# A gated stage's third sum of weights: from VectorE to a chained pair of adding transfers

**Profile.** How to read it: one execution, slowest core, us unless ns; L and a number is a source line. 1 busy time by engine, 2 the same in 40 slices (tenths; PEclk the granted TensorE clock), 3 DMA queues, 4 the chain that set the end, 5 groups by cost and what they waited for, 6 DMA issues and landing times.

```text
span 2021.8 us, 32634 instructions
## 1 busy us (share of the span) xinstructions
PE 2004.9 (99%) x12670; PEld 1757.3 (87%) x12670; DVE 1459.2 (72%) x2427; ACT 986.8 (49%) x1607; POOL 244.3 (12%) x266
## 2 busy tenths in 40 slices
PE   9999999999999999999999999999999999999998
PEld 7999988778899988988788899988877798999887
DVE  7988833786888863587778988833667879988733
ACT  5555622354445542453454655622557754555522
POOL 0000000500000000000002122000536520122001
PEclk9999999999999999999999999999999999999999
DMA  8322233322232223321321677333256624666232
GB/s 263 120 105 105 84 102 106 133 67 84 84 105 105 100 87 99 106 105 63 95 84 69 166 186 185 101 102 112 106 138 170 165 71 136 172 183 173 86 99 70
DMA packets 90141, 236.99 MB, mean 117 GB/s; under 512 B 47728, under 2 KB 51104, under 8 KB 73616
## 3 DMA queue, kind: packets, MB, share of 16 engines
q1 hardware_dynamic: 72896, 184.04, 27.8%
q0 software_dynamic: 14768, 37.49, 8.5%
q10 hardware_dynamic: 2336, 13.52, 2.0%
HBM read 211.86 MB, written 7.38 MB: 108 GB/s over the span
## 4 chain that ended last, share of the span: by engine, by line
PE 92%; DVE 5%; POOL 1%; ACT 1%; issue 1%; DMA 0%; SPq 0%; DVEq 0%; POOLq 0%
PE ps L1285 29%; PE ps L1286 28%; PE ps L1287 28%; DVE act L2557 1%; PE ps L512 1%; PE ps L525 1%; PE ps L718 1%; PE ps L736 1%; PE ps L703 1%; DVE w_lo L1794 1%; DVE w_lo L1784 0%; PE ps L1262 0%; PE ps L1272 0%; PE ps L1307 0%; DVE g_exps L792 0%
## 5 line engine op out<-in xcount | busy, mean ns | idle before, releaser
L1794 DVE TENSOR_TENSOR w_lo<-raw,w_hi 128x2048 fp32r<-128x2048 f32 (+3 forms) x144 | 287.7, 1998 | 153.8 <-ACT w_hi L1766 145.6
L1285 PE MATMUL ps<-act,w_hi 128*128 128x512 f32 (+1 forms) x1026 | 376.2, 367 | 2.7 <-DVE w_lo L1794 1.6
L1286 PE MATMUL ps<-act,w_hi 128*128 128x512 f32 (+1 forms) x1026 | 371.8, 362 | 0.0
L1287 PE MATMUL ps<-act,w_lo 128*128 128x512 f32 (+1 forms) x1026 | 371.8, 362 | 0.0
L1285 PE MATMUL ps<-xq,w_hi 128*128 128x256 f32 x1024 | 290.2, 283 | 1.4 <-DVE w_lo L1794 1.0
L1286 PE MATMUL ps<-xq,w_hi 128*128 128x256 f32 x1024 | 289.8, 283 | 0.0
L1287 PE MATMUL ps<-xq,w_lo 128*128 128x256 f32 x1024 | 289.7, 283 | 0.0
L1285 PEld LDWEIGHTS ps<-act,w_hi 128*128 128x128 f32 x1026 | 193.5, 189 | 40.3 <-issue 7.9
L1287 PEld LDWEIGHTS ps<-act,w_lo 128*128 128x128 f32 x1026 | 193.6, 189 | 30.4
L1286 PEld LDWEIGHTS ps<-act,w_hi 128*128 128x128 f32 x1026 | 193.7, 189 | 28.8
L1285 PE MATMUL ps<-xq,w_sum_hi 128*128 128x256 f32 x768 | 217.6, 283 | 0.5 <-ACT up L2010 0.5
(11 more groups left out here) (301 smaller groups left out, 3978.8 us busy)
## 6 DMA issues: line engine op xcount, KB each, us to landing
raw<-in_w_up SPq DMA_DIRECT2D x87, 1024.0 KB, 4.8
raw<-in_w_down SPq DMA_DIRECT2D x29, 768.0 KB, 4.2
raw<-in_w_in SPq DMA_DIRECT2D x20, 1024.0 KB, 4.8
raw<-in_w_down SPq DMA_DIRECT2D x29, 640.0 KB, 3.8
raw<-in_w_out SPq DMA_DIRECT2D x8, 1024.0 KB, 4.8
w_sum<-in_w_up POOLq DMA_DIRECT2D x32, 256.0 KB, 4.4
raw<-raw POOLq DMA_DIRECT2D x32, 256.0 KB, 3.3
w_sum_odd<-in_w_up POOLq DMA_DIRECT2D x32, 256.0 KB, 4.5
```

The costliest lines, as they stand in the source:

```text
L1285: pe.matmul(own, hi, rhs_hi, start=start, stop=False, skip_group_check=more)
L1286: pe.matmul(own, hi, rhs_lo, start=False, stop=False, skip_group_check=more)
L1287: return pe.matmul(own, lo, rhs_hi, start=False, stop=stop, skip_group_check=more)
L1794: eng.tensor_tensor(w_lo[:, w], raw[:, w], w_hi[:, w].bitcast(F32), ALU.subtract).then_inc(lo_rounded, 1)
```

**Old kernel.**

| what | before |
|---|---|
| median of three runs | 2024.47 us |
| profiled execution | 2023.55 us |
| its span in the trace | 2021.8 us |
| TensorE busy | 2004.9 us (99% of the span) |
| VectorE busy | 1459.2 us (72%) |
| granted TensorE clock, mean | 0.999 |
| from 1135 to 1300 us, in the third gated stage: TensorE, VectorE, DMA | 163.94, 144.90 of 165.00 us, share 0.62 |
| from 1750 to 1890 us, in the fourth gated stage: TensorE, VectorE, DMA | 140.00, 120.12 of 140.00 us, share 0.62 |
| TensorE waiting for `up` of line 2641, all 32 times | 0.4 us |

**Task.**

```python
def conv_ffn(y, w_up, conv_w, conv_b, w_down):
    S = y.shape[1]
    up = y @ w_up
    u, v = jnp.split(up, 2, axis=-1)
    u_pad = jnp.pad(u, ((0, 0), (CONV_WIDTH - 1, 0), (0, 0)))
    c = conv_b
    for j in range(CONV_WIDTH):
        c = c + conv_w[j] * u_pad[:, j:j + S]
    return (jax.nn.gelu(c, approximate=False) * v) @ w_down
```

**Modification.** In the third and fourth stage `sum_pair` does nothing any more. GpSimd issues two more transfers for each pair: a copy of quarter 0 from HBM into `w_sum` 0 (`copy_own`), and one that adds the changed quarter 2 of `raw` onto it, issued after that copy and the transfer that changed quarter 2 have both landed (`second_landed`). `fourth_sum` and the rounding of sum 0 wait for the last one. The copy for the next pair waits until `fourth_sum` and the rest of sum 0 of this pair are done, since both read `w_sum` 0, which has one buffer; the next pair's first adding transfer stands behind it in GpSimd's order.

```diff
--- before.py
+++ after.py
@@ -400,6 +400,7 @@
         w_sum_hi_ready, w_sum_lo_ready = sem("w_sum_hi_ready"), sem("w_sum_lo_ready")
         fourth_ready = sem("fourth_ready")
         third_landed, copy_landed, fifth_landed = ([sem(f"{name}_landed{k}") for k in range(2)] for name in ("third", "copy", "fifth"))
+        own_landed, second_landed = ([sem(f"{name}_landed{k}") for k in range(2)] for name in ("own", "second"))
 
 
         NEG, ROW, INV = (tiny[:, 16 * k:16 * (k + 1)] for k in range(3))
@@ -1150,7 +1151,7 @@
         def summed(st, f, count):
 
             n, whole = seven_index(st, f), 2 * (KF - PLAIN)
-            return 4 * n + count if n < whole else 4 * whole + 2 * (n - whole) + count - 2
+            return 4 * n + count if n < whole else 4 * whole + n - whole + count - 3
 
         def turn(st, f):
 
@@ -1998,6 +1999,8 @@
                 n = seven_index(st, f)
                 if st.evac == "conv" and c == 1:
                     eng.wait_ge(fifth_landed[f % 2], turn(st, f))
+                elif st.evac == "conv" and c == 0:
+                    eng.wait_ge(second_landed[f % 2], turn(st, f))
                 else:
                     eng.wait_ge(w_summed, summed(st, f, (3, 4, 4)[c]))
                 if n:
@@ -2530,19 +2533,21 @@
                 g1, _, u1, u2 = (quad(own, k) for k in range(4))
                 wait(eng, w_sum_lo_ready, 3 * n)
                 if st.evac == "conv":
-                    eng.wait_ge(third_landed[f % 2], turn(st, f))
+                    return
+                eng.wait_ge(raw_landed[q % 2], 16 * (q // 2 + 1))
+                eng.tensor_tensor(quad(w_sum, 1), g1, u1, ALU.add).then_inc(w_summed, 1)
+                eng.wait_ge(w_summed, summed(st, f, 1))
+                eng.tensor_tensor(u1, u1, u2, ALU.add).then_inc(w_summed, 1)
+                eng.wait_ge(w_summed, summed(st, f, 2))
+                eng.tensor_tensor(quad(w_sum, 0), g1, u1, ALU.add).then_inc(w_summed, 1)
+
+            def fourth_sum(st, f):
+
+                q = st.q0 + f
+                if st.evac == "conv":
+                    eng.wait_ge(second_landed[f % 2], turn(st, f))
                 else:
-                    eng.wait_ge(raw_landed[q % 2], 16 * (q // 2 + 1))
-                    eng.tensor_tensor(quad(w_sum, 1), g1, u1, ALU.add).then_inc(w_summed, 1)
-                    eng.wait_ge(w_summed, summed(st, f, 1))
-                    eng.tensor_tensor(u1, u1, u2, ALU.add).then_inc(w_summed, 1)
-                    eng.wait_ge(w_summed, summed(st, f, 2))
-                eng.tensor_tensor(quad(w_sum, 0), g1, u1, ALU.add).then_inc(w_summed, 1)
-
-            def fourth_sum(st, f):
-
-                q = st.q0 + f
-                eng.wait_ge(w_summed, summed(st, f, 3))
+                    eng.wait_ge(w_summed, summed(st, f, 3))
                 eng.tensor_tensor(quad(w_sum, 2), quad(w_sum, 0), quad(raw[:, q % 2 * PAIR:(q % 2 + 1) * PAIR], 1), ALU.add).then_inc(w_summed, 1)
 
             def rest_sum(st, f, c):
@@ -3032,17 +3037,27 @@
                 if f == PLAIN:
                     eng.wait_ge(ssum_ready, KD * (st.stat + 1))
                     copy_gate(st, f)
+                    copy_own(st, f)
                 eng.wait_ge(raw_landed[q % 2], 16 * (q // 2 + 1))
                 eng.dma_start(quad(own, 2), quad(own, 3), accum_op=ALU.add).then_inc(third_landed[f % 2], 16)
                 eng.wait_ge(copy_landed[f % 2], turn(st, f))
                 eng.dma_start(sum_at(st, f, 1), quad(src, 2), accum_op=ALU.add).then_inc(fifth_landed[f % 2], 16)
+                eng.wait_ge(own_landed[f % 2], turn(st, f))
+                eng.wait_ge(third_landed[f % 2], turn(st, f))
+                eng.dma_start(quad(w_sum, 0), quad(own, 2), accum_op=ALU.add).then_inc(second_landed[f % 2], 16)
                 if f + 1 < KF:
                     if f > PLAIN:
                         eng.wait_ge(w_sum_lo_ready, 3 * n - 1)
                     copy_gate(st, f + 1)
+                    eng.wait_ge(w_summed, summed(st, f, 4))
+                    eng.wait_ge(w_sum_lo_ready, 3 * n + 1)
+                    copy_own(st, f + 1)
 
             def copy_gate(st, f):
                 eng.dma_start(sum_at(st, f, 1), quad(weights[st.name][f], 0)).then_inc(copy_landed[f % 2], 16)
+
+            def copy_own(st, f):
+                eng.dma_start(quad(w_sum, 0), quad(weights[st.name][f], 0)).then_inc(own_landed[f % 2], 16)
 
             for st in stages:
                 if st.name in ("up3", "up4"):
```

More of the change, by code:

```diff
@@ L2532, in sum_pair @@
                 if st.evac == "conv":
-                    eng.wait_ge(third_landed[f % 2], turn(st, f))
-                else:
-                    eng.wait_ge(raw_landed[q % 2], 16 * (q // 2 + 1))
-                    eng.tensor_tensor(quad(w_sum, 1), g1, u1, ALU.add).then_inc(w_summed, 1)
-                    eng.wait_ge(w_summed, summed(st, f, 1))
-                    eng.tensor_tensor(u1, u1, u2, ALU.add).then_inc(w_summed, 1)
-                    eng.wait_ge(w_summed, summed(st, f, 2))
+                    return
[4 more added lines that the diff above has]
+                eng.wait_ge(w_summed, summed(st, f, 2))
                 eng.tensor_tensor(quad(w_sum, 0), g1, u1, ALU.add).then_inc(w_summed, 1)
@@ L2544, in fourth_sum @@
                 q = st.q0 + f
-                eng.wait_ge(w_summed, summed(st, f, 3))
+                if st.evac == "conv":
+                    eng.wait_ge(second_landed[f % 2], turn(st, f))
+                else:
+                    eng.wait_ge(w_summed, summed(st, f, 3))
                 eng.tensor_tensor(quad(w_sum, 2), quad(w_sum, 0), quad(raw[:, q % 2 * PAIR:(q % 2 + 1) * PAIR], 1), ALU.add).then_inc(w_summed, 1)
```

**Predicted.** TensorE was taken to set the 10.08 us step; a buffer loop of 11.4, about 11.5 us, would add about 1.4 us in some 30 steps, 42 us: 2066 us, 8 in 10 between 2034 and 2106.

**After the run.** Slower: a run takes 7.3% more time than it did.

The changed kernel takes 2172.01 us (median of 4 runs, 2169.98 to 2174.02) against 2024.4 us before: a ratio of 1.073, 95% interval 1.0717 to 1.0743, so 148 us slower. The span of the profiled run is 2170.8 us.

What follows compares the result with a forecast made beforehand.

Steps and rivals of the forecast that it cites:

- a ring through the one buffer of sum 0: Third and fourth gated stage: copy, adding transfers and VectorE wait on each other, about 11.5 us against a step of 10.08.
- Almost nothing: VectorE, third and fourth gated stage: removing its 0.69 us addition buys at most the few tenths that TensorE waits there.
- 3.83 + 4.25 + 3.3 = 11.4 us: Each step of the changed stages: VectorE's sums, the copy's landing and the chained transfer, in series, against 10.08 us.
- VectorE, fourth sum to the end of the rest of sum 0: VectorE, 1212.29 to 1216.12 before the change: 3.83 us before the next copy may start.
- copy and the first adding transfer behind it, up to the next issue: GpSimd's transfers: copy 4.25 us; adding transfer, issued 0.57 us later and taking 3.3, lands at about the same time.
- chained transfer, to the fourth sum: The second adding transfer, after the first has landed: another 3.3 us before the next fourth sum starts.
- more traffic beside the load of a pair: Transfers in each changed step: together with signals, this takes the sum from 11.4 to about 11.5 us.
- about 11.5 with signals: Each changed step: 11.4 us of terms with signals and added traffic, against a step of 10.08 us.
- Its upper end: Forecast up to 2106 us: if landing times count from the end of the issue, each changed step nears 12.5 us.

**Why the prediction was wrong.**

The prediction was slower by 42 us, from 2024 to 2066 us, with a range up to 2106; measured were 2172 us, 148 us more. Its direction and its mechanism held; the sizes of its sum did not.

**The main cause, held.** The prediction said that the change makes a ring through the one buffer of sum 0 that is longer than a step: the next pair's copy waits for VectorE's rest of this sum, the adding transfers come after it, and VectorE's fourth sum after those. It is what costs the time. In the trace after, a typical step's ring closes without TensorE in it and takes 14.94 us where 10.08 us were needed. Over the two stages the steps grew by 152 us in all, from 158.3 to 233.8 us and from 158.5 to 234.7 us between the first and the sixteenth fourth sum, which is the loss of 148 us and a little more. With a second buffer for odd pairs, and every transfer kept, the kernel took 2063.1 us: 109 of the 148 us came back.

**What VectorE gains, held.** "Almost nothing" was expected of the addition taken off VectorE. Its busy time fell from 1459.2 to 1438.8 us, and none of that can be seen in the time: in the step of 14.94 us VectorE then waits 6.44 us for the transfer that replaced the addition.

**The step that failed: 3.83 + 4.25 + 3.3 = 11.4 us for the ring.** Term by term, from the chain of waits after, in the step of 14.94 us:

| term | forecast, us | measured, us |
|---|---|---|
| VectorE, fourth sum to the end of the rest of sum 0 | 3.83 | 3.84 |
| signal from VectorE to GpSimd's next issue | none | 0.56 |
| copy and the first adding transfer behind it, up to the next issue | 4.25 | 0.54 + 6.13 + 0.55 = 7.22 |
| chained transfer, to the fourth sum | 3.3 | 3.32 |
| together | 11.4 | 14.94 |

The term that is off most is the copy with the first adding transfer: 7.22 us for 4.25. That adding transfer was priced at 3.3 us, its median before, and thought to land together with the copy. But that median came from a transfer that GpSimd issued once the load of a pair (1 MB) had landed. VectorE's rest of the pair's weights frees a slot of the weights and so starts the next load; the rest of sum 0 comes right behind it in VectorE's order. What waits for the rest of sum 0 therefore starts about 1 us after a load does (1.0 to 1.5 us in these traces), and runs beside it. With nothing of the change but this wait, and no transfer added, the same transfer took 6.0 us and the kernel 2074.8 us, 50 us slower. A further copy issued ahead of it left it at 6.1 us, and where no load ran beside it, at the start of the changed stage, it took 3.4 us. The prediction named "more traffic beside the load of a pair" and gave it, together with the signals, a tenth of a microsecond.

The page "DMA: Bandwidth & Descriptors" of the Trainium skill, section "Queues, rings and completion order", has each DMA engine go round between the queues that have work for it, a packet of each in turn. These traces fit it, though they don't show the turns: the load goes out by SyncE's queue and the transfer by GpSimd's, and beside each other the transfer goes from 3.4 to 6.0 us and the load from 4.8 to 5.7 us.

**The small terms.** From a landing, or VectorE's end, to GpSimd's next issue the chain shows 0.55 us, twice in the ring. One of the two was partly in the forecast, since the 4.25 us of the copy were read at the next issue, about 0.3 us after the landing. The other was left out, and "about 11.5 with signals" had room for a tenth of a microsecond: an estimated 0.5 us in some 30 steps, 15 us, against a forecast of 42 us in all.

**The range.** Its upper end took only one doubt, whether the landing times count from the end of the issue (they count from its start: the chain has the transfer issued at 1179.08 landed 6.13 us later), and left the transfers at their old durations. No way of getting slower that went through the load was in it.

**What a second buffer doesn't give back.** 39 us stay with it. The step is then 11.6 us in the mean, the load takes 7.5 us and the chained transfer 8.0 us, since they now run beside each other and the copies. In part of the steps the chain of waits goes through load, first and chained transfer, VectorE, and the next load of the same slot; in others it goes through TensorE. How much of the 39 us this longer ring holds was not tried, and stays open.

**What to carry to other kernels.**

An addition handed to transfers costs nothing only while its landing is off the path; before doing so, write down the ring that its destination buffer closes (last reader, issue, transfers in series, first reader) and compare it with the step. Price each transfer at the moment at which it will run, not by its median: a signal that also starts a large load puts everything behind it beside that load. Look at other transfers issued just ahead, too: behind two of them, and with no load, it took 5.3 us instead of 3.4. And count each hand-over to the issuing engine, here 0.3 to 0.55 us.

**What was not expected of the hardware.**

A transfer of 256 KB that adds from SBUF to SBUF took 3.3 to 3.5 us in the median where neither a load nor more than one copy had been issued in the 2 us before it, and 6.0 to 6.2 us when a load of 1 MB from HBM had been issued on another queue about 1.0 to 1.5 us earlier, whether or not a copy stood between the two. It took 5.3 us without any load, right behind another such transfer and a copy, and 8.0 us overlapped with a load and two copies. One that was issued 1.3 us ahead of a load, at 1120.84 in the changed kernel, still took 3.3 us.

TensorE's granted clock fell as well, to a mean of 0.93 in the stretch from 1140 to 1290 us. In the step from 1193.48 to 1210.00 us TensorE stood for 3.25 us, waiting for ScalarE, and what followed ran at half the clock, 1.2 GHz (busy line, clock in the last column but two):

```profile
1203.90:1207.00 3.10, 2.99 (x14) 2.99 (x15) 1.40 (x3) 0.96 (x3) 0.00 (x0) 0.50 0.69 159
```

That step took 16.52 us; its first adding transfer took 7.73 us, and its chain of waits passes through TensorE. The section on the clock gate of the page "TensorE: Matmul & The Clock Gate" of the Trainium skill says that the throttled state is the default and activity releases it; the fall after standing still agrees. The step of 14.94 us has no TensorE in its ring. What the lower clock costs in the longer steps was not separated.
